# A two-block transformer kernel: state-space preparation moved to VectorE, seventeen modulation products moved to the second block, hidden high parts written by ScalarE

## The edit

Three things are moved. The products with index 5 to 21 of the first feed-forward no longer stand there: the first feed-forward keeps five, four follow in the mixing part, 22 stay in the second feed-forward, and seventeen (31 to 47) go to layer 0 of the second block, with slots in a part of `retz` and a copy of the condition vectors in `retv`. The wide state-space operations go from GpSimd to VectorE. And `hid[0]` is written by ScalarE instead of VectorE.

```diff
+EARLY_MODS = 5
+FFN_MODS = [0, EARLY_MODS + 4]
+LATE_MOD = FFN_MODS[1] + FT
@@ ScalarE, feed-forward
+                def gated_high(f, count):
+                    act.wait_ge(s("gated"), count)
+                    act.activation(hid[0][:, f % 4, :], sil[:, f % 4, :], ACT.Copy).then_inc(s("hid_high"), 1)
...
                     part(3 * f + 3)
-                    load_mod(act, m0 + f + 1)
+                    gated_high(f, FT * n + f + 1)
+                    if f < EARLY_MODS:
+                        load_mod(act, m0 + f + 1)
                     part(3 * f + 4)
@@ ScalarE, second block
             act.wait_ge(block2_loaded, 32)
+            load_mod(act, LATE_MOD)
+            load_mod(act, LATE_MOD + 1)
+            late = [LATE_MOD + 2]
+            def next_mod(l):
+                if l == 0 and late[0] < MODS:
+                    load_mod(act, late[0])
+                    late[0] += 1
...
                         take((part, l, j), diffz[:, (0 if part == "dk" else 4) + j, 0:t_], tokens=t_)
+                        if (part, j) > ("dk", 1):
+                            next_mod(l)
                 for tt in range(4):
                     take(("dv", l, tt), diffv[:, tt, :], tokens=BW, unit=("dv", l, 3))
+                    next_mod(l)
                 for j in range(4):
                     take(("dg", l, j), diffz[:, 8 + j, 0:tok], ACT.Silu, tokens=tok)
+                    next_mod(l)
+                while l == 0 and late[0] < MODS:
+                    next_mod(l)
@@ VectorE, first feed-forward
+                    if half == 0:
+                        tt_(v(0, k), v(0, k - 1), over(LR), ALU.mult)
+                        tt_(v(1, k), v(1, k - 1), over(LR), ALU.mult)
+                        link(tt_(wide(t512), v(1, k - 1), over(QI), ALU.mult))
+                    else:
+                        link(tt_(wide(u512), v(0, k - 1), over(QI), ALU.mult))
+                        tt_(v(0, k), v(0, k), wide(t512), ops[0])
+                        link(tt_(v(1, k), v(1, k), wide(u512), ops[1]))
...
                     v, hi, lo = sil[:, f % 4, :], hid[0][:, f % 4, :], hid[1][:, f % 4, :]
-                    dve.wait_ge(s("gated"), count)
-                    dve.tensor_copy(hi, v).then_inc(s("hid_high"), 1)
                     dve.wait_ge(s("hid_high"), count)
                     tt_(lo, v, hi.bitcast(F32), ALU.subtract).then_inc(hidden_ready, 1)
...
+                if n == 0:
+                    for f in range(1, FT - 1):
+                        part(3 * f + 2)
+                        gated(f, f + 1)
+                        part(3 * f + 3)
+                        gated_low(f, f + 1)
+                        if f < EARLY_MODS:
+                            modulation(f)
+                        elif f < EARLY_MODS + 2:
+                            turn_tables(f - EARLY_MODS)
+                        else:
+                            input_powers(f - EARLY_MODS - 2)
+                        part(3 * f + 4)
@@ VectorE, second block
-                low_until(("dq", l, 2))
-                rope("dk", l)
-                low_until(("dg", l, 1))
-                rope("dq", l)
-                low_until(("dg", l, 3))
+                for upto, part in ((("dq", l, 2), "dk"), (("dg", l, 1), "dq"), (("dg", l, 3), None)):
+                    for name in UNITS[UNIT["dk", l, 3]:UNIT[upto] + 1]:
+                        if SPLIT[name] >= made[0]:
+                            low_until(name)
+                            if l == 0 and late[0] < MODS:
+                                modulation(late[0])
+                                late[0] += 1
+                    if part:
+                        rope(part, l)
+                if l == 0:
+                    while late[0] < MODS:
+                        modulation(late[0])
+                        late[0] += 1
+                    finish_mods(1)
@@ GpSimd
-            for k in range(1, CH):
...
-                    tt_(im(0), re(0), over(LR), ALU.mult)
-                    tt_(im(1), re(1), over(LR), ALU.mult)
-                    tt_(wide(t512), re(1), over(QI), ALU.mult)
-                    link(tt_(wide(u512), re(0), over(QI), ALU.mult))
-                    tt_(im(0), im(0), wide(t512), a)
-                    link(tt_(im(1), im(1), wide(u512), b))
...
+            pool.wait_ge(s("s5_y"), 4)
+            wait_taken(pool, ("s5y", 3))
+            for st in range(2):
+                pool.tensor_copy(late_cond(st), cond_silu(st)).then_inc(s("cond_kept"), 1)
```

More of the change, by code:

```diff
@@ L230, in two_block_kernel @@
         cond_silu = lambda st: cond_at[:, 4 * st:4 * st + 4, T:2 * T]
+        mod_junk = sb("mod_junk", [P, 2 * T], F32)
         lnr = sb("lnr", [P, 2 * T])
@@ L320, in two_block_kernel @@
         o_dif, o_ret, o_mlp = diffz[:, 8:12, :], retz[:, 8:12, :], mlpu[:, 0:4, :]
+        as_mod = lambda v: quarter(v.rearrange("p a b -> p (a b)"))
+        late_mod_slot = lambda m: as_mod(retz[:, 8 + 2 * (m % 2):10 + 2 * (m % 2), :])
+        late_cond = lambda st: as_mod(retv[:, 2 * st:2 * st + 2, :])
         def rounded(at):
@@ L413, in load_mod @@
                 eng.wait_ge(s("mod_used"), m - 1 + body)
-            eng.dma_start(mod_slot(m), mod_stream[m + body]).then_inc(s(f"mod_loaded{m % 2}"), 16)
+            slot = mod_slot(m) if m < LATE_MOD else late_mod_slot(m)
+            eng.dma_start(slot, mod_stream[m + body]).then_inc(s(f"mod_loaded{m % 2}"), 16)
         DT, LRE, LIM, R, K, GC, GS, COS, SIN, PR, QI, DEN, CR, CI, TMP, LR = range(16)
@@ L1093, in gate @@
                     act.activation(sil[:, f % 4, :], bank(4 + f % 4, 0, T), ACT.Silu).then_inc(silu_ready, 1)
+                def gated_high(f, count):
+                    act.wait_ge(s("gated"), count)
+                    act.activation(hid[0][:, f % 4, :], sil[:, f % 4, :], ACT.Copy).then_inc(s("hid_high"), 1)
                 base = SPLIT[tag, "w1", 0]
-                m0 = 26 * n
+                m0 = FFN_MODS[n]
                 part = lambda m, body=0: high_part(SPLIT_UNITS[base + m], body)
@@ L1102, in ffn @@
                 part(4)
-                lead = 4 * (1 - n)
+                gated_high(0, FT * n + 1)
+                lead = 8 * (1 - n)
                 for f in range(1, 1 + lead):
@@ L1107, in ffn @@
                     part(3 * f + 3)
-                    load_mod(act, m0 + f + 1)
+                    gated_high(f, FT * n + f + 1)
+                    if f < EARLY_MODS:
+                        load_mod(act, m0 + f + 1)
                     part(3 * f + 4)
-                if n == 0:
-                    act.wait_ge(s("angle_ready"), 1)
-                    act.activation(s5v[:, 7:9, :], s5v[:, 5:7, :], ACT.Sin, scale=TWO_PI).then_inc(s("angle_sin"), 1)
+                    if f == 4:
+                        act.wait_ge(s("angle_ready"), 1)
+                        act.activation(s5v[:, 7:9, :], s5v[:, 5:7, :], ACT.Sin, scale=TWO_PI).then_inc(s("angle_sin"), 1)
                 with act.Fori(0, (FT - 2 - lead) // 4) as it:
@@ L1118, in ffn @@
                         part(3 * f + 3, 12 * it)
-                        load_mod(act, m0 + f + 1, 4 * it)
+                        gated_high(f, FT * n + f + 1 + 4 * it)
+                        if n == 1:
+                            load_mod(act, m0 + f + 1, 4 * it)
                         part(3 * f + 4, 12 * it)
@@ L1122, in ffn @@
                 gate(FT - 1, UNIT[tag, "w3", FT - 1] + 1)
-                if n == 0:
-                    load_mod(act, 22)
+                gated_high(FT - 1, FT * n + FT)
             def take(name, dst, func=ACT.Copy, tokens=T, unit=None, **kw):
@@ L1175, in _ @@
             take_input(0)
-            load_mod(act, 23)
+            load_mod(act, EARLY_MODS + 1)
             take_input(1)
@@ L1180, in _ @@
             take_input(2)
-            load_mod(act, 24)
+            load_mod(act, EARLY_MODS + 2)
             take_input(3)
@@ L1185, in _ @@
             take(("kc",), zq[:, 6, :])
-            load_mod(act, 25)
+            load_mod(act, EARLY_MODS + 3)
             take(("vc",), vcT)
@@ L1195, in _ @@
             take(("q", 0), zq[:, 0, :])
-            load_mod(act, 26)
+            load_mod(act, EARLY_MODS + 4)
             take(("q", 1), zq[:, 1, :])
@@ L1375, in _ @@
                 root(0, bank(7), 2 * T, sumsq_ready, 6 + 2 * l, D, rstd_ready)
+                if l == 0:
+                    act.wait_ge(s("cond_kept"), 2)
                 for k in range(KT):
@@ L1502, in modulation @@
                 out_at = lambda st: mods[:, :, :, :].rearrange("p l f s -> p (l f s)")[:, bass.ds(2 * (m + body) + st, 1)]
-                stt(quarter(lnr[:, :].bitcast(BF16)), mod_slot(m), 1.0, cond_silu(0), ALU.mult, ALU.mult,
+                w, silu = (mod_slot(m), cond_silu) if m < LATE_MOD else (late_mod_slot(m), late_cond)
+                stt(quarter(mod_junk[:, :].bitcast(BF16)), w, 1.0, silu(0), ALU.mult, ALU.mult,
                     accum_out=out_at(0)).then_inc(s("mod_half"), 1)
```

(115 more changed lines are left out.)

## The program it belongs to

```python
# block 1: h is 256 tokens x 1024
h = h + 0.5 * swiglu(rmsnorm(h, norm_ffn1), w1, w3, w2)      # swiglu: (silu(x @ w1) * (x @ w3)) @ w2, hidden 2816
# o_s5: state-space scan over 32 groups of 64 complex states
lam = complex(a_re, a_im); a_bar = exp(lam * dt); b_coef = (a_bar - 1.0) / lam
bu = complex(uf @ b_re, uf @ b_im) * b_coef
_, state = associative_scan(combine, (a_seq, bu), axis=1)
h = h + concatenate([o_nsa, o_s5]) @ w_out
h = h + 0.5 * swiglu(rmsnorm(h, norm_ffn2), ...)
h = h + gate * (p @ w_ple);  h = rmsnorm(h, norm_final)
# block 2, layers l = 0 and 1, with a second stream ctx of 256 tokens
shift, scale, gate = split(silu(c) @ w_mod[l] + b_mod[l])            # w_mod[l]: 1024 x 3072
shift_c, scale_c, gate_c = split(silu(c_ctx) @ w_mod[l] + b_mod[l])
h = rms_norm(x, g_pre) * (1 + scale) + shift
x = x + gate * rms_norm(merge_branches(retention, chunk_mlp, diff_attention), g_post)
```

## The kernel as it stood

| | |
|---|---|
| median of 3 runs | 1726.63 us (1720.39 to 1727.83) |
| profiled execution | 1726.41 us, span 1724.7 us, mean granted clock 0.955 |
| PE busy | 1562.5 us (91%) |
| DVE busy | 959.6 us (56%) |
| ACT busy | 713.8 us (41%) |
| POOL busy | 216.9 us (13%) |

### One profiled run, no edit

How to read it: one execution, slowest core, us unless ns; L and a number is a source line. 1 busy time by engine, 2 the same in 40 slices (tenths; PEclk the granted TensorE clock), 3 DMA queues, 4 the chain that set the end, 5 groups by cost and what they waited for, 6 DMA issues and landing times.

```text
span 1724.7 us, 25940 instructions
## 1 busy us (share of the span) xinstructions
PE 1562.5 (91%) x9958; PEld 1369.0 (79%) x9958; DVE 959.6 (56%) x1474; ACT 713.8 (41%) x1201; POOL 216.9 (13%) x193
## 2 busy tenths in 40 slices
PE   7978989789999987998798898999997998988996
PEld 6978989658999976875577777888774887878996
DVE  6899877454888856325532335233326446435554
ACT  5323355164344446235433253222325355445443
POOL 4999100003000031001000000000000010010000
PEclk9989999899999989999998899999998999989998
DMA  8755755305777731321111112333320332314662
GB/s 288 229 169 176 234 169 179 133 26 209 239 238 245 240 120 51 109 87 41 44 61 61 50 61 85 99 110 110 102 82 25 118 108 68 111 59 145 202 203 89
DMA packets 79190, 223.22 MB, mean 129 GB/s; under 512 B 6656, under 2 KB 32256, under 8 KB 78464
## 3 DMA queue, kind: packets, MB, share of 16 engines
q1 hardware_dynamic: 54528, 195.20, 35.2%
q10 hardware_dynamic: 24576, 26.82, 5.0%
HBM read 220.94 MB, written 1.05 MB: 129 GB/s over the span
## 4 chain that ended last, share of the span: by engine, by line
PE 77%; DVE 10%; ACT 5%; DMA 3%; issue 3%; POOL 0%; DVEq 0%; SPq 0%; ACTq 0%
PE ps L468 64%; DVE w_lo L408 3%; DMA ring<-stream 3%; PE ps L478 2%; DVE lnr L1503 1%; ACT area L1306 1%; PE ps L883 1%; PE ps L924 1%; ACT w_hi L1076 1%; PE ps L867 1%; PE ps L941 1%; PE ps L823 1%; DVE area L1970 1%; PE ps L904 1%; DVE area L1798 1%
## 5 line engine op out<-in xcount | busy, mean ns | idle before, releaser
L468 PE MATMUL ps<-hn_hi,w_hi 128*128 128x256 f32 (+1 forms) x1888 | 616.1, 326 | 45.1 <-DVE w_lo L408 19.4
L408 DVE TENSOR_TENSOR w_lo<-ring,w_hi 128x1024 fp32r<-128x1024 f32 (+1 forms) x331 | 412.7, 1252 | 374.8 <-ACT w_hi L1076 371.1
L468 PE MATMUL ps<-hn_lo,w_hi 128*128 128x256 f32 (+1 forms) x1888 | 605.1, 320 | 0.0
L468 PE MATMUL ps<-hn_hi,w_lo 128*128 128x256 f32 (+1 forms) x1888 | 605.0, 320 | 0.0
L1076 ACT ACTIVATE w_hi<-ring 128x1024 fp32r<-128x1024 f32 (+1 forms) x347 | 359.7, 1037 | 413.9 <-DMA ring<-stream 274.6
L468 PEld LDWEIGHTS ps<-hn_hi,w_hi 128*128 128x128 f32 x1888 | 367.4, 195 | 77.8 <-issue 28.1
L468 PEld LDWEIGHTS ps<-hn_lo,w_hi 128*128 128x128 f32 x1888 | 367.3, 195 | 24.0
L468 PEld LDWEIGHTS ps<-hn_hi,w_lo 128*128 128x128 f32 x1888 | 366.3, 194 | 24.4
L1130 ACT ACTIVATE area<-ps 128x512 f32<-128x512 f32 (+1 forms) x164 | 80.7, 503 | 334.5 <-PE ps L468 327.5
L468 PE MATMUL ps<-area_r,w_hi 128*128 128x256 f32 (+1 forms) x512 | 119.2, 327 | 2.9 <-DVE w_lo L408 2.9
L468 PE MATMUL ps<-hid_hi,w_hi 128*128 128x256 f32 x352 | 103.8, 295 | 17.7 <-DVE w_lo L408 17.4
(11 more groups left out here) (290 smaller groups left out, 1818.6 us busy)
## 6 DMA issues: line engine op xcount, KB each, us to landing
ring<-stream SPq DMA_DIRECT2D x359, 512.0 KB, 3.7
mod_at<-mod_stream ACTq DMA_DIRECT2D x46, 512.0 KB, 5.3
pk<-pack ACTq DMA_DIRECT2D x1, 1610.0 KB, 7.3
pk<-pack SPq DMA_DIRECT2D x1, 1549.0 KB, 12.0
h<-x_in SPq DMA_DIRECT2D x1, 1024.0 KB, 4.8
cond_at<-cond SPq DMA_DIRECT2D x2, 512.0 KB, 13.8
mod_at<-mod_stream SPq DMA_DIRECT2D x2, 512.0 KB, 12.2
hc<-ctx_in ACTq DMA_DIRECT2D x1, 1024.0 KB, 9.3
```

The costliest lines, as they stand in the source:

```text
L408: eng.tensor_tensor(lo[:, 0:w], raw, hi[:, 0:w].bitcast(F32), ALU.subtract).then_inc(lo_ready[who], 1)
L468: m = pe.matmul(dst, w_, x_, start=(start and n == 0), stop=(stop and n == 2), skip_group_check=True)
```

## Expected

VectorE, slowed beside GpSimd, was taken to bind the first feed-forward where the matrix engine should. From 1726.6 us, 20 us gained there and about 25 us lost in the second block's first layer gave about 1731 us, range 1717 to 1741.

## Measured

About level: a run takes 0.49% less time than it did.

The changed kernel takes 1713.98 us (median of 20 runs, 1710.34 to 1722.02) against 1723.01 us for the kernel before in the same session: a ratio of 0.9951, with a 95% interval of 0.9937 to 0.9964. It is faster, by 9 us or 0.5%. I had forecast 1731 us, 1717 to 1741, from a median of three runs of 1726.63 us for the kernel before; its median of 20 is 3.6 us lower. The profiled execution spans 1712.9 us (before: 1724.7), 11.8 us less.

The account below looks back on a forecast made before the run.

Parts of the forecast that it names:

- the two sides: First feed-forward: 20 us gained; layer 0 of the second block: about 25 us lost to the late products.
- 20 us gained in the first feed-forward: First feed-forward: 17 us of TensorE's waits for low parts taken back, plus about 3 us of low-clock matmuls.
- 17 of the 20.1 us of waits: Between 30 and 310 us TensorE waits 20.1 us for low parts; the change was to take back 17.
- 3 us for matmuls at a lowered clock: First feed-forward: about 3 us regained from the low-clock matmuls that follow waits for low parts.
- held back waits: First feed-forward: waits expected to remain, from small GpSimd operations and a table switch before 80 us.
- slowed operations made VectorE the limit: First feed-forward: VectorE binds; beside GpSimd's state-space tables a low-part subtraction takes 2089 ns, undisturbed 1222 ns.
- My 6.4 us for a tile after the change: First feed-forward: a VectorE slot holds about 6.4 us, under the 8.6 us of the matrix engine's 72 matmuls.
- ScalarE's takes hold up the loads: Second block's first layer: ScalarE issues loads only as it takes results, delaying products ahead of "dg" 0 and "rk" 0.
- 9.5 and 11.5 us of loss: Second block's first layer: matrix engine waits some 9.5 us ahead of "dg" 0 and some 11.5 us ahead of "rk" 0.
- nothing would hide there: Second block's first layer: the units ran as one stretch of 27.24 us before, so no added wait is hidden.
- 1715 us: Other case: late loads land in 3 us and queues hide one of two waits, so the loss is 10 us.
- The high parts written by ScalarE: First feed-forward: each hidden high part moves to ScalarE, part of bringing a VectorE slot to about 6.4 us.

## Review

### Why the prediction was wrong

The mechanism had two sides, and both were there. The main cause of the outcome: the first feed-forward ends 30.1 us earlier, because VectorE no longer has both the modulation products and operations slowed by GpSimd, and so no longer keeps TensorE waiting; and layer 0 of the second block takes 21.7 us longer, because TensorE waits twice for low parts that stand behind late products. With 3.4 us from elsewhere that is 11.8 us of span. I had the two sides at 20 and 25 us, and so the sign wrong. The forecast also started from a median of three runs that lay 3.6 us above the later one of 20; with that shift taken out the time would be 1717.6 us, at the low edge of 1717 to 1741, but the sign is wrong either way.

**"20 us gained in the first feed-forward": this is the term that failed.** I took 17 of the 20.1 us of waits that the trace lists, and 3 us for matmuls at a lowered clock. Between 80 and 180 us the kernel before did 601 matmuls and the changed one 841. The 240 missing ones are 28.5 us: 18.5 us idle and 10 us below the full clock. Over the whole first feed-forward, with 1600 matmuls in each kernel, it is 19.5 us less idle and 10.6 us less busy. The granted clock was 0.91 between 80 and 180 us, while TensorE stopped again and again for up to 2.9 us, and is 1.00 now. So the idle time was 2.5 us more than my 17, and the clock was worth three times what I gave it: the 3 us for it had no row behind them, and it is the term that carries most of the miss. I also held back waits that did not come back: the changed kernel has 0.7 us of them.

**That slowed operations made VectorE the limit: half of the story.** Beside GpSimd a low part took 2089 ns instead of 1222, and a hidden tile with its product asked 12.7 us of VectorE, where TensorE needs 8.6. My 6.4 us for a tile after the change fits: VectorE is busy for 6.3. (My working gave 8.6 us for TensorE from 336 matmuls in 40.69 us; that makes 8.7, and nothing hangs on it.) The Trainium skill, page "SBUF — State Buffer", section "SBUF: two separate sides", says that VectorE and GpSimd share a port pair as "an exclusive lock, not a bandwidth split", which a VectorE operation with two inputs in SBUF needs. The traces agree: in the kernel before, the low part of a hidden tile (two SBUF inputs) took 1269 ns against 425 undisturbed, and the gating multiply, one of whose inputs is in PSUM, 407 against 414. Two SBUF inputs are not the only form that slows: the copy to the high part, with one SBUF input, took 810 ns against 294. But with the wide work put back on GpSimd in the changed kernel the slowdown was back (1746 and 1322 ns) and TensorE still did 841 matmuls in 100 us. With the wide work left out of the kernel before, products in place, the first feed-forward ended 20.0 us earlier, although that kernel's own memsets cost it about 5 us at the start. Either remedy takes most of the gain, and the change pays for both. But leaving the wide work out is not the same as moving it: on VectorE it takes three operations of about 0.69 us per tile, and with the products in place that would be about 3 x 1.22 + 1.13 + 2.44 + 2.1 = 9.3 us, over TensorE's 8.6, by my estimate. No run has the wide work on VectorE and the products in place.

**"ScalarE's takes hold up the loads": right, and it came where I said, with the size a little off.** A take is ScalarE copying a finished result out of TensorE's PSUM banks, and the load that follows it in ScalarE's program waits with it. VectorE stood 18.2 us at one load, issued only after the fourth "dv" unit, and TensorE went 7.9 us from the last "dv" matmul to the first "dg" one, 1.7 of them eight rotation matmuls that were there before. Ahead of "rk" 0 it waited 11.2 us. I had 9.5 and 11.5 us of loss. The late loads landed in 4.1 us (median), not in the 5.3 us of the modulation loads of the kernel before; the one behind the fourth "dv" unit went out as the take began and not 0.6 us later; and the rotation should have been taken off, which leaves 6.2 us of loss at the first wait. The slower matmuls after the two waits cost 2.9 us (96 in 24.67 us, where 0.227 us each makes 21.8) and 2.1 us (24 in 7.51 us instead of 5.45), where I had about 2 each.

**That nothing would hide there: right.** With the late products left out, the kernel took 1692.03 us and the stretch 105.3 us, exactly as before. With GpSimd issuing the loads it took 1702.64 us, and 13.4 of the 21.7 us were back; 5.5 us of wait ahead of "rk" 0 stayed. With the low parts put ahead of the products it took 1705.77 us, and a new wait of 14.4 us stood at the first attention maxima.

**The rest.** I named 1715 us as what happens if the late loads land in 3 us and one of the two waits in layer 0 is hidden. A time near it came, but not for that reason: neither wait was hidden, and the gain was larger. (With a loss of 10 us the sum would have been 1716.6 us.) The high parts written by ScalarE, which I put in the sum as VectorE time saved, are worth nothing that shows: written by VectorE again, 1713.99 us, a ratio of 0.9965 to the kernel before against 0.9951.

### What to carry to other kernels

When an engine starves TensorE, read the gain from the number of matmuls in an undisturbed stretch against the disturbed one, not from the listed waits, since the matmuls between short stops can be slower too: here they ran at a granted clock of 0.91. When two loads together overfill an engine, add up what it needs per tile and check whether removing one of them is enough before finding a home for both: here the products' new home cost 22 us, and with them gone the wide work could have stayed where it was. Work moved into an in-order queue is free only if its input is already there when the queue reaches it. Look at which engine issues the load and at what that engine waits for, and at everything that stands behind the moved work, since putting one item ahead only moves the wait to the next.

### What the runs showed of the hardware

- VectorE's slowdown beside GpSimd depends on where the inputs lie: 1222 to 2089 ns with two SBUF inputs, 294 to 810 ns for a copy with one SBUF input, but 414 to 407 ns for a multiply with one input in SBUF and one in PSUM. A modulation product of two SBUF inputs went from 1218 to 2186 ns in its first half.
- The late loads of 512 KB, issued by GpSimd's queue instead of ScalarE's, gave VectorE 5.2 us of waiting for loads instead of 27.7 us. The Trainium skill, page "DMA: Bandwidth & Descriptors", section "Issuing engines are not separate DMA queues", says that DMAs of different issuing engines run on the same 16 DMA engines, and that issuing from several saves only the time of the issue. This run fits: the late loads took 4.5 us to land (median) from GpSimd's queue and 4.1 us from ScalarE's, so the gain came from the moment of issue.
- After a stop of 11.2 us the next 24 matmuls of 512 columns took 7.51 us instead of 5.45 us, at a mean granted clock of 0.74; after one of 5.5 us, in the kernel with the loads issued by GpSimd, they took 8.31 us, at 0.67. The longer stop was not the dearer one. The low level is 1.2 GHz and the full one 2.4 GHz; both stretches hold both.
